# Attention with the mask in spare rows, 128x128 stationaries, and PSUM handed on two tiles at a time

**Profiler page.** One profiled execution on the slowest core, in us unless ns is written; L12 is line 12 of the kernel. 1 busy time (PEld: TensorE's weight loads), 2 busy tenths in 40 slices (PEclk: granted clock), 3 DMA queues, 4 the chain that ended last, 5 costly groups with the idle time before them and its releaser, 6 DMA issues.

```text
span 3293.5 us, 51625 instructions
## 1 busy us (share of the span) xinstructions
PE 3128.3 (95%) x20598; PEld 3058.9 (93%) x20598; DVE 1187.9 (36%) x1912; ACT 1082.6 (33%) x1369; POOL 2042.0 (62%) x876
## 2 busy tenths in 40 slices
PE   7999999999998888799999999998999999999997
PEld 7999999999998888677799999998999999999996
DVE  8832222222227697744442121212422222222223
ACT  5323333333333444222233333332433333333332
POOL 7656666666665443422376766676666666666663
PEclk9999999999998898899999999999999999999998
DMA  6544444444444332122244544444454444445443
GB/s 213 162 128 150 149 147 150 149 149 151 147 152 122 104 96 61 54 66 76 77 128 139 157 142 153 141 154 141 130 153 147 150 149 147 152 147 151 149 147 101
DMA packets 237693, 442.89 MB, mean 134 GB/s; under 512 B 14160, under 2 KB 33168, under 8 KB 237584
## 3 DMA queue, kind: packets, MB, share of 16 engines
q1 hardware_dynamic: 237584, 441.34, 44.3%
HBM read 436.81 MB, written 4.47 MB: 134 GB/s over the span
## 4 chain that ended last, share of the span: by engine, by line
PE 75%; DVE 11%; POOL 7%; issue 5%; ACT 1%; DMA 0%; POOLq 0%; SPq 0%; DVEq 0%; ACTq 0%
PE banks L396 23%; PE banks L398 23%; PE banks L397 23%; POOL wlo L391 7%; PE banks L1148 2%; DVE hlo L1341 1%; DVE hf L1354 1%; PE banks L1175 1%; DVE s5v L1362 1%; DVE elh L1362 1%; PE banks L1114 0%; PE banks L1165 0%; PE banks L423 0%; PE banks L425 0%; PE banks L424 0%
## 5 line engine op out<-in xcount | busy, mean ns | idle before, releaser
L391 POOL TENSOR_TENSOR wlo<-raw,whi 128x1024 fp32r<-128x1024 f32 (+4 forms) x848 | 2009.8, 2374 | 1192.7 <-ACT whi L386 1192.1
L386 ACT ACTIVATE whi<-raw 128x1024 fp32r<-128x1024 f32 (+4 forms) x848 | 867.6, 1027 | 1800.4 <-PE banks L398 1699.1
L396 PE MATMUL banks<-hhi,whi 128*128 128x320 f32 (+1 forms) x4016 | 1251.1, 312 | 45.3 <-issue 13.9
L397 PE MATMUL banks<-hlo,whi 128*128 128x320 f32 (+1 forms) x4016 | 1245.8, 310 | 0.0
L398 PE MATMUL banks<-hhi,wlo 128*128 128x320 f32 (+1 forms) x4016 | 1245.5, 310 | 0.0
L396 PEld LDWEIGHTS banks<-hhi,whi 128*128 128x128 f32 x4016 | 760.8, 189 | 49.3 <-issue 25.9
L397 PEld LDWEIGHTS banks<-hlo,whi 128*128 128x128 f32 x4016 | 760.7, 189 | 0.3
L398 PEld LDWEIGHTS banks<-hhi,wlo 128*128 128x128 f32 x4016 | 760.2, 189 | 0.0
L396 PE MATMUL banks<-phi,whi 128*128 128x320 f32 x1408 | 438.2, 311 | 19.9 <-DVE plo L1522 19.9
L397 PE MATMUL banks<-plo,whi 128*128 128x320 f32 x1408 | 437.5, 311 | 0.0
L398 PE MATMUL banks<-phi,wlo 128*128 128x320 f32 x1408 | 437.4, 311 | 0.0
(11 more groups left out here) (272 smaller groups left out, 2966.6 us busy)
## 6 DMA issues: line engine op xcount, KB each, us to landing
raw<-i_ffn_w_gate SPq DMA_DIRECT2D x176, 512.0 KB, 3.7
raw<-i_ffn_w_up SPq DMA_DIRECT2D x176, 512.0 KB, 3.7
raw<-i_ffn_w_down SPq DMA_DIRECT2D x176, 512.0 KB, 3.5
raw<-i_w_in SPq DMA_DIRECT2D x136, 512.0 KB, 3.7
raw<-i_w_post SPq DMA_DIRECT2D x80, 512.0 KB, 3.6
raw<-i_w_uq SPq DMA_DIRECT2D x16, 384.0 KB, 3.3
raw<-i_w_mem_k SPq DMA_DIRECT2D x8, 512.0 KB, 4.0
raw<-i_w_mem_v SPq DMA_DIRECT2D x8, 512.0 KB, 3.5
```

Of the source, the lines that this page charges most:

```text
L386: e.activation(whi[:, c % SPL, 0:size], raw[:, slot, 0:size], ACT.Copy).then_inc(w_hi, 1)
L391: e.tensor_tensor(wlo[:, c % SPL, 0:size], raw[:, c % RAW, 0:size], whi[:, c % SPL, 0:size].bitcast(F32), ALU.subtract).then_inc(w_lo, 1)
L396: e.matmul(out, hi_s, hi_m, start=start, stop=False)
L397: e.matmul(out, hi_s, lo_m, start=False, stop=False)
```

**Timings so far.**

| what | value |
|---|---|
| median of three runs | 3299.07 us |
| the profiled execution's own time | 3295.41 us |
| its span in the trace | 3293.5 us |
| mean granted TensorE clock | 0.975 |
| TensorE busy | 3128.3 us, 95% |
| VectorE, ScalarE, GpSimd busy | 36%, 33%, 62% |
| TensorE busy, 1300 to 1350 us (clock 0.76) | 30.28 of 50 us |
| TensorE busy, 1350 to 1400 us (clock 0.92) | 39.87 of 50 us |
| TensorE busy, 1400 to 1450 us (clock 0.87) | 47.16 of 50 us |
| TensorE busy, 1500 to 1550 us (clock 1.00) | 47.23 of 50 us |

**Task.**

```python
CHUNK = 64
def _mla_attend(q_nope, q_rope, q_pos, k_nope, k_rope, v, k_pos):
    s = (jnp.einsum("bqhd,bkhd->bhqk", q_nope, k_nope)
         + jnp.einsum("bqhr,bkr->bhqk", q_rope, k_rope)).astype(jnp.float32) * MLA_SCALE
    visible = (k_pos[None, :] // CHUNK) <= (q_pos[:, None] // CHUNK)
    s = jnp.where(visible[None, None], s, NEG_INF)
    p = jax.nn.softmax(s, axis=-1).astype(v.dtype)
    return jnp.einsum("bhqk,bkhd->bqhd", p, v)
...
q = (_rmsnorm(c_q, p["q_norm"]) @ p["w_uq"])   # 16 heads of 128 + 64 (rotated) columns
k_nope = (lat @ p["w_uk"])                     # lat: latent of 512, 16 heads of 128
v = (lat @ p["w_uv"])
```

**Change tried.** The third product of the score goes. A head's rotated query part lies in 64 of 128 rows of its own tile `qrope[:, h]`; two of the other rows hold ones for the queries of chunk 0 and of chunk 2, and the same rows of `kr` hold -1e30 for the keys of chunk 1 and of chunk 3. The third query tile takes queries 192 to 319, and only its upper 64 rows are read; all transposes and value products are over 128x128, with zeros in the padding of `p_sb`. The four banks of a group (three for `uq`) are finished, copied and taken again two at a time, in the first and last chunk of a group. S, T and V stand in other slots, VectorE's order follows them, and the GLU's second window goes to banks 0 to 3.

```diff
-    tiles=[(0, 128, 0, 128, 4, 0), (128, 128, 0, 256, 4, 128), (256, 64, 256, 192, 5, 0)],
+    tiles=[(0, 0, 128, 0, 128, 4, 0), (128, 0, 128, 0, 256, 4, 128), (192, 64, 64, 256, 192, 5, 0)],
...
+        def in_pairs(n, tiles, first, last, free):
+            if not (first or last):
+                for q in range(n):
+                    for m in range(tiles):
+                        yield q, m, False
+                return
+            for pair in (range(0, 2), range(2, tiles)):
+                if first and pair[0] == 2:
+                    free()
+                for q in range(n):
+                    for m in pair:
+                        yield q, m, last and pair[0] == 0 and q == n - 1 and m == 1
+
+        def pair_products(e, c, n, width, tiles, ahi, alo, k, first, last, free, cols=N, i=None, per=0):
...
+            for q, m, ends in in_pairs(n, tiles, first, last, free):
+                a, b = wh[:, q, m * P:(m + 1) * P], wl[:, q, m * P:(m + 1) * P]
+                ins = three(e, banks[:, m, 0:cols], a, b, ahi[:, k + q, 0:cols], alo[:, k + q, 0:cols],
+                            first and q == 0, last and q == n - 1)
+                if ends:
+                    ins.then_inc(pair_done, 1)
+            ins.then_inc(w_used, 1)
...
-                def extra(h, t, q0, nq, k0, nk):
-                    ops = [(qrope[:, h // 2, q0:q0 + nq], kr[:, h % 2, k0:k0 + nk])]
-                    if t < 2:
-
-                        m0 = C_MASK + (128 if t == 0 else 0)
-                        ops.append((const[0:1, C_HALF:C_HALF + nq], const[0:1, m0:m0 + nk]))
-                    return ops
+                def extra(h, q0, k0, nk):
+
+                    return [(qrope[:, h, q0:q0 + P], kr[:, h % 2, k0:k0 + nk])]
...
                     if part == "S":
-                        if h == 0 and i is not None or h == 0 and base > AT_MLA:
-                            wait(e, half_free[0], GR_MLA[0] + base - AT_MLA + 4, i, 4)
+                        if h == 0:
+                            wait(e, half_free[0], done + 6, i, 8)
...
-                    beside = {0: ["S0"], 2: ["S1", "T0"], 3: ["V0"], 5: ["S2", "T1"], 6: ["V1"],
-                                               7: ["S3", "T2"], 8: ["V2"], 9: ["T3"], 10: ["V3"]}
+                    beside = {0: ["S0"], 2: ["S1"], 3: ["T0"], 4: ["V0"], 5: ["S2"], 6: ["T1"], 7: ["S3", "V1"],
+                              8: ["T2"], 9: ["V2"], 10: ["T3"], 11: ["V3"]}
...
-                beside = [["S0"], ["S1", "T0"], ["V0", "S2", "T1"], ["V1", "S3", "T2"], ["V2", "T3", "V3"]]
+                beside = [["S0"], ["S1", "T0"], ["V0", "S2", "T1"], ["V1", "S3", "T2"], ["V2"], ["T3"], ["V3"], []]
...
                 e.wait_ge(kr_rotated, 1)
-                e.memset(kr[64:128, 0, :], 0.0)
-                e.memset(kr[0:64, 1, :], 0.0)
+                for z in range(2):
+                    spare = slice(64 - 64 * z, 128 - 64 * z)
+                    e.memset(kr[spare, z, :], 0.0)
+                    link(e.memset(qrope[spare, z:4:2, :], 0.0))
+                    for row, chunk in ((spare.start, 0), (spare.start + 32, 2)):
+                        at = 64 * chunk
+                        e.memset(qrope[row:row + 1, z:4:2, at:at + 64], 1.0)
+                        ins = e.memset(kr[row:row + 1, z, at + 64:at + 128], -1e30)
+                    link(ins)
...
                 def take_window(group, base, i=None):
 
+                    wait(e, pair_done, 4 * base + group + 1, i, 4)
+                    if group < 2:
+                        ins = e.tensor_copy(qn[:, 2 * group:2 * group + 2, :], banks[:, 0:2, 0:N])
+                    elif group == 2:
+                        ins = e.tensor_copy(kn[:, 0:2], banks[:, 0:2, 0:KEYS])
+                    else:
+                        ins = e.tensor_copy(vv[:, 0:2], banks[:, 0:2, :])
+                    ins.then_inc(half_free[0], 1)
                     wait(e, w_used, CH_MLA + 12 * base + (4, 8, 10, 12)[group], i, 12)
                     if group < 2:
-                        e.tensor_copy(qn[:, 2 * group:2 * group + 2, :], banks[:, 0:2, 0:N])
                         ins = e.tensor_copy(qraw[:, group], banks[:, 2, 0:N])
                     elif group == 2:
-                        ins = e.tensor_copy(kn[:], banks[:, 0:4, 0:KEYS])
+                        ins = e.tensor_copy(kn[:, 2:4], banks[:, 2:4, 0:KEYS])
                     else:
-                        ins = e.tensor_copy(vv[:], banks[:, 0:4, :])
+                        ins = e.tensor_copy(vv[:, 2:4], banks[:, 2:4, :])
                     ins.then_inc(half_free[0], 1)
...
                 e.wait_ge(mkv_out, 32)
-                attention_pass(MEM_ATT, AT_MEM, mem_p, mem_pT, lambda h: ymf[:, h, :], 0, between=beside_memory)
+                for p_sb in mem_p:
+                    ins = e.memset(p_sb[0:64, 512:768], 0.0)
+                ins.then_inc(pads_clear, 1)
+                e.wait_ge(pads_clear, 1)
+                attention_pass(MEM_ATT, AT_MEM, mem_p, mem_pT, lambda h: ymf[:, h, :], 0, between=beside_memory, after=after_memory)
```

More of the change, by code:

```diff
@@ L99 @@
 MLA_ATT = dict(
-    tiles=[(0, 128, 0, 128, 4, 0), (128, 128, 0, 256, 4, 128), (256, 64, 256, 192, 5, 0)],
+    tiles=[(0, 0, 128, 0, 128, 4, 0), (128, 0, 128, 0, 256, 4, 128), (192, 64, 64, 256, 192, 5, 0)],
     pcols=[0, 128, 384],
[L102 to L105, removed]
+    turns=[(0, 0, 6, 0), (1, 0, 6, 128), (1, 128, 6, 256), (2, 0, 7, 0), (2, 128, 7, 128)],
+    turned=384, pv_bank=7,
+    pv=[(0, 0, 256, 0, True, False), (1, 256, 128, 128, False, True),
+        (2, 384, 64, 256, True, False), (3, 448, 64, 256, False, True)],
     scale=MLA_SCALE)
 MEM_ATT = dict(
-    tiles=[(0, 128, 0, 256, 4, 0), (128, 128, 0, 256, 4, 256), (256, 64, 256, 256, 5, 0)],
+    tiles=[(0, 0, 128, 0, 256, 4, 0), (128, 0, 128, 0, 256, 4, 256), (192, 64, 64, 256, 256, 5, 0)],
     pcols=[0, 256, 512],
[L110 to L114, removed]
+    turns=[(0, 0, 6, 0), (1, 0, 6, 128), (0, 128, 6, 256), (1, 128, 6, 384), (2, 0, 7, 0), (2, 128, 7, 128)],
+    turned=512,
+    pv=[(0, 0, 256, 0, True, False), (1, 256, 256, 0, False, True),
+        (2, 512, 64, 256, True, False), (3, 576, 64, 256, False, True)],
+    pv_bank=7, scale=MEM_SCALE)
 def build(nc, t_in, t_out):
@@ L250, in build @@
         kr = L.take("kr", [2, KEYS])
-        krot = L.take("krot", N)
+        qrope = L.take("qrope", [4, N])
         assert L.at <= v0
@@ L255, in build @@
         qraw = K1.take("qraw", [2, N])
-        qrope = K1.take("qrope", [2, N])
+        K1 = Region(v16 + 14080)
         kn = K1.take("kn", [4, KEYS])
-        mla_p0 = K1.take("mla_p0", 576)
+        mla_p0 = K1.take("mla_p0", 640)
         assert K1.at <= v0 + 40960
@@ L263, in build @@
         mla_pT = K2.take("mla_pT", 512)
-        mla_p = [mla_p0, K2.take("mla_p1", 576)]
+        mla_p = [mla_p0, K2.take("mla_p1", 640)]
         past = K2.take("past", [4, PAST])
@@ L275, in build @@
         gylo = Region(n0).take("gylo", [8, N], F32R)
-        U = Region(v0 + 40960)
-        sgl = U.take("sgl", [8, N])
+        sgl = Region(v0 + 20480).take("sgl", [8, N])
         yalo = Region(v0).take("yalo", [HEADS, N], F32R)
@@ L410, in products, with pair_token_products @@
                                 first and q == 0, last and q == n - 1)
+            ins.then_inc(w_used, 1)
[12 more added lines that the diff above has]
+        def pair_products(e, c, n, width, tiles, ahi, alo, k, first, last, free, cols=N, i=None, per=0):
+            wait(e, w_lo, c + 1, i, per)
+            s = c % SPL
+            wh = whi[:, s, 0:n * width].rearrange("p (t c) -> p t c", t=n)
+            wl = wlo[:, s, 0:n * width].rearrange("p (t c) -> p t c", t=n)
+            for q, m, ends in in_pairs(n, tiles, first, last, free):
[4 more added lines that the diff above has]
+                    ins.then_inc(pair_done, 1)
+            ins.then_inc(w_used, 1)
+        def pair_token_products(e, c, n, tiles, ahi, alo, k, first, last, free, i=None, per=0):
+            wait(e, w_lo, c + 1, i, per)
+            s = c % SPL
+            wh = whi[:, s, :].rearrange("p (t c) -> p t c", t=n)
+            wl = wlo[:, s, :].rearrange("p (t c) -> p t c", t=n)
+            for q, m, ends in in_pairs(n, tiles, first, last, free):
+                o = banks[:, m, :]
+                sl = slice(m * P, (m + 1) * P)
+                e.matmul(o, ahi[:, k + q, sl], wh[:, q, :], start=first and q == 0, stop=False)
+                e.matmul(o, alo[:, k + q, sl], wh[:, q, :], start=False, stop=False)
+                ins = e.matmul(o, ahi[:, k + q, sl], wl[:, q, :], start=False, stop=last and q == n - 1)
+                if ends:
+                    ins.then_inc(pair_done, 1)
             ins.then_inc(w_used, 1)
@@ L837, in softmax @@
                     wait(e, max_ready, h + 1, i, 4)
[L838 to L841, removed]
+                    for t, (q0, r0, nq, k0, nk, bank, col) in enumerate(att["tiles"]):
```

(109 more changed lines are left out.)

62 lines of the change are left out of this document (38 added, 24 removed).

**Predicted.** TensorE was taken to bound the attention, busy 47 of 50 us in later passes. Terms -16.6 - 3 - 17 + 4 + 2 = -30.6 us, with a little clock returning, gave 3266 us, range 3250 to 3283.

**After the run.** Change in run time: -1.8%.

The changed kernel took 3241.31 us, the median of four runs (3240.84 to 3247.05), beside 3300.77 us for the kernel before (3295.45 to 3304.88). The ratio is 0.9824 with a 95% interval of 0.9806 to 0.9842: faster by about 58 us. The forecast was 3266 us with a range down to 3250; the kernel gained nearly twice what was forecast.

What follows compares the result with a forecast made beforehand.

Steps and rivals of the forecast that it cites:

- -19.6 us of products: Attention: TensorE products saved, 16.6 us from dropping the mask's product plus 3 us from uniform stationaries.
- -11 us of waits: Attention and GLU: -17 us for the `vv` and `qraw` waits, +4 us for memsets, +2 us at the GLU's end.
- The mask's product: Latent attention scores: dropping it from every head saves 0.42 and 0.62 us, 1.04 us a head, 16.6 us over 16 heads.
- Uniform stationaries: Attention: shorter changes of stationary size save some 0.2 us a head, 3 us in all, an estimate.
- the cost of the sample's tile: Latent attention score: the sample's tile costs the same columns as before, 0.80 us.
- The clock: TensorE: a little of the clock lost after waits (0.87 at 1400 us) may return, taking the forecast to 3266 us.
- Handing on two banks at a time: Attention: TensorE fills one pair while VectorE empties the other; 17 us off `vv` and `qraw` waits of 12.6 and 6.1.
- The order of the work: Attention passes: if smaller copies and new order make VectorE late, waits return, about 3307 us; chance of slower 0.04.
- The memory attention: Before its first maximum: some twelve more VectorE memsets lengthen a TensorE wait already 6.3 us; +4 us.
- The end of the GLU: Its second window sits in banks the merge wants and the last head comes two chunks later; +2 us.

**Why the prediction was wrong.**

The main cause of the measured 58 us is that TensorE works less in the attention, and that the new order and hand-over let this reach the end. Between the first memory score and the merge its work fell from 303.8 to 259.0 us, 45 us, and its waits from 38.7 to 31.7 us, 7 us. Of the 45 us, 34 are fewer and shorter products and 11 come from the clock: it was granted at half for less of the time (an estimate from the granted clock, 17.6 us lost before and 6.9 after).

The prediction had -19.6 us of products, some -2.5 us of clock and, net, -11 us of waits. So the products were mis-sized by 14 us and the clock by 8; the waits came out 4 us short in sum.

- **The mask's product, forecast at 1.04 us a head, 16.6 us in all.** About right in time, too low for the score. Put back in the changed kernel on one row it cost 15.4 us, but it lengthens a score from 1.82 to 3.25 us, 1.43 us a head; put back on a 128x128 stationary of zeros but for that row it costs 0.66 us, its columns. The other 0.77 us goes with the odd size, and a part of it falls on the products before and after the mask, where the prediction did not look.
- **Uniform stationaries, forecast at 0.2 us a head, 3 us in all. This is the step that failed.** The prediction named no row for the 0.2 us. With the 64-wide and 64-row tiles put back alone a score takes 2.20 us instead of 1.82, the transposes of a head 0.68 instead of 0.46 and its value products 1.28 instead of 1.02: 0.86 us a head, four times the forecast, though only some 7 us of it reached the time there, since TensorE's waits were shorter in return. Together with the mask a head's score, transposes and value products went from 3.43 + 0.74 + 1.27 to 1.82 + 0.46 + 1.02 us, 2.14 us a head or 34 us over 16 heads, against 19.6 forecast. The prediction took the cost of the sample's tile as its columns, 0.80 us for two products of 192, without seeing that the same columns could take 0.51 us between uniform neighbours. Summed over all heads, without what the clock took, these are 87.5 us before and 55.4 after, 32 us less; the memory attention's tiles give another 2 us (14.6 to 12.6), and all other products of the stretch took the same 184 us in both kernels.
- **The clock, to which the prediction gave some 2.5 us.** It gave back 11 us, the second term that was mis-sized. In the kernel before, after a wait of 7.4 us, the granted clock was 0.87 from 1400 to 1450 us, and the first latent score took 6.50 us at a clock of 0.5 instead of 3.43; in the kernel after it was 1.00 in that stretch. Most of it came back with the new order and the pairs: 17.6 us were lost to it before, 15.9 with the shapes and the mask's rows alone, 12.6 with the new order as well, 6.9 with the hand-over in pairs on top.
- **The changes of size as a mechanism.** With one edit to the kernel before, the mask's stationary made 128x128, it ran in 0.9957 of its time, 14 us less by the medians, with the same products; a score took 2.85 us instead of 3.43, which is 9 us of it. Where the stationary changes size, the neighbours are longer too: beside a one-row product of 128 columns the product before it took 0.32 us and the one after, of 256 columns, 0.54, against 0.22 and 0.43 between uniform ones. The Trainium skill, TensorEngine Tiling (Array Packing), section Key Properties, says that "changing tiling mode (not just tile) drains the TensorE"; the traces here fit that, with 0.77 us a score for two one-row products, and 0.38 us for two neighbouring ones of 64 columns, which have one change there and one back instead of two. That the drain is what costs the time here was not tried by itself.
- **Handing on two banks at a time, forecast at -17 us.** Undone alone it costs 14.3 us, and that this is near the forecast is luck: it was not the old waits that it saved. With whole groups but the new order the waits for `vv` and `qraw` are 1.6 and 2.5 us, not 12.6 and 6.1, so the new order had already removed most of them. The pairs saved something else: in a looped pass of 58.7 us instead of 54.7, 1.7 us of short waits for all the copies and some 1.7 us in which the granted clock fell to 0.5 behind them.
- **The order of the work, which the prediction counted mostly as a cost.** With the shapes and the mask alone, in the old order, the kernel gained about 19 us, just the 19.6 us that the prediction gave them. That is luck too: TensorE's work fell by 31 us but its waits rose by 14, since part of what TensorE saved turned into waits, most of all for VectorE's normalising (10.0 us, 3.2 before). The new slots and order took about 13 us of waits out and gave about 25 us more by the times, 18.8 us in the stretch of the trace; most of it, 15.3 us, lies in the memory attention, where the way from its first score to the first latent score went from 87.0 to 71.7 us.
- **The memory attention, forecast at +4 us for the memsets.** The delay came: the second memory score started at 1339.99 us instead of 1336.65, 3.3 us later. But the pass as a whole went from 83.4 to 70.3 us, since the waits of 1.3 to 7.4 us that stood behind VectorE in it went with the new order. The prediction carried the delay and not this gain.
- **The end of the GLU, forecast at +2 us.** The wait before the merge was 7.1 us: the last head now ends two chunks before the merge, and VectorE's sixteen steps on `hlo` took 13.6 us instead of 7.5. Against it stand 4.6 us of waits for VectorE in the last head before, which are gone.

**What to carry to other kernels.**

A short product on an odd size of stationary was paid for by its neighbours as well, 0.1 us on either side here: price it with the product before it and the one after, and compare with the same columns between uniform neighbours. Filling a small operand up to 128x128 with zeros can be cheaper than leaving it small; here that one edit gave 14 us by the medians, of which the scores explain 9. And time that an engine saves reaches the end only if the engine that feeds it is ahead: look for the next wait in the chain before adding the saving up. Short waits can cost more than the profile lists for them: with whole groups the granted clock fell behind them, and that took as much time as the waits did.

**What the runs showed of the hardware.**

With whole groups handed on, TensorE's granted clock fell to 0.5 for 3.4 us in each looped pass, after a wait of 2.1 us and, 1.1 us later, one of 0.3 us; with two banks at a time, where the first of these waits stood alone, it stayed at 1.00. A product of 448 columns took 0.37 us from start to start at 0.5 and 0.20 at 1.00.

VectorE and GpSimd stood in each other's way. The timeline of the kernel after (start us, us, engine, line, operation, tiles, count, idle before):

```profile
1417.06 5.04 DVE L1745 TENSOR_SCALAR mla_p<-mla_p,stats 128x128 f32<-128x128 f32 x3
1417.23 4.75 POOL L393 TENSOR_TENSOR wlo<-raw,whi 128x1024 fp32r<-128x1024 f32 x2 [2.65 <-ACT whi L388]
...
1423.95 0.74 PE L1215 MATMUL banks<-const,mla_p 128*128 128x128 f32 x5 [2.11 <-issue]
```

The three scalings of a head take 5.04 us here, beside two splits of weights on GpSimd (4.75 us); at 1398.95 us, with no split beside them, all three took 0.88 us. Singly, the middle one took 2.48 us, as long as one split; the median of all of them is 0.32 us and the longest 2.55. They end when GpSimd ends, and only then, from 1422.12 us, the maxima and the copy out of the head before follow, and the transposes at 1423.95: this is the wait of 2.1 us in each looped pass, which the profile lists as `issue`. The Trainium skill, SBUF — State Buffer, section Who interferes with whom, says that VectorE in its two-port modes and GpSimd share a pair of ports, held for a whole instruction, and that the one that comes second blocks; the row agrees, with 2.48 us beside a split of 2.4 us. VectorE's steps on `hlo` at the GLU's end (13.6 us for sixteen) were slow beside splits too: the three that started during a split took 2.4 to 2.7 us and ended 0.35 us after it, the thirteen others took 0.54 us, as all sixteen did in the kernel before, where none started during a split. No kernel was run without the splits.
